# A linear recurrence run between half chunks of its own gate projection, and an opening without the filter network

**Profiler page.** One profiled execution on the slowest core, in us unless ns is written; L12 is line 12 of the kernel. 1 busy time (PEld: TensorE's weight loads), 2 busy tenths in 40 slices (PEclk: granted clock), 3 DMA queues, 4 the chain that ended last, 5 costly groups with the idle time before them and its releaser, 6 DMA issues. The chain is left out here.

```text
span 2942.1 us, 53275 instructions
## 1 busy us (share of the span) xinstructions
PE 2823.3 (96%) x21514; PEld 2666.7 (91%) x21514; DVE 1572.1 (53%) x1842; ACT 1147.6 (39%) x1312; POOL 72.1 (2%) x63
## 2 busy tenths in 40 slices
PE   6999989999999999999999998889999999999998
PEld 6999987799998887999999996459999999999998
DVE  6445554556444455566664444546665555554443
ACT  4343443234334354443344444014444444443332
POOL 1000002001000000010000000000010000000000
PEclk8999997699999999999999999899999999999999
DMA  5555540054544332555555553104555555555553
GB/s 175 173 174 175 171 136 1 23 178 157 176 164 144 129 102 71 179 184 187 180 178 185 186 185 93 36 0 165 194 168 189 186 179 184 193 186 185 181 182 126
DMA packets 123693, 445.86 MB, mean 152 GB/s; under 512 B 13594, under 2 KB 15925, under 8 KB 123440
## 3 DMA queue, kind: packets, MB, share of 16 engines
q1 hardware_dynamic: 122208, 438.82, 44.9%
q0 software_dynamic: 1360, 5.27, 0.5%
HBM read 441.94 MB, written 2.10 MB: 151 GB/s over the span
## 5 line engine op out<-in xcount | busy, mean ns | idle before, releaser
L1479 PE MATMUL PS<-XH,hi 128*128 128x256 f32 (+1 forms) x5408 | 1539.6, 285 | 51.5 <-DVE lo L825 36.8
L1481 PE MATMUL PS<-XH,lo 128*128 128x256 f32 (+1 forms) x5408 | 1534.5, 284 | 0.0
L1480 PE MATMUL PS<-XL,hi 128*128 128x256 f32 (+1 forms) x5408 | 1534.4, 284 | 0.0
L825 DVE TENSOR_TENSOR lo<-raw,hi 128x1024 fp32r<-128x1024 f32 x760 | 937.5, 1247 | 912.6 <-ACT hi L455 901.6
L455 ACT ACTIVATE hi<-raw 128x1024 fp32r<-128x1024 f32 x760 | 796.2, 1057 | 1074.8 <-PE PS L1481 1047.6
L1479 PEld LDWEIGHTS PS<-XH,hi 128*128 128x128 f32 x5408 | 1024.5, 189 | 57.5 <-issue 35.4
L1480 PEld LDWEIGHTS PS<-XL,hi 128*128 128x128 f32 x5408 | 1024.9, 190 | 0.0
L1481 PEld LDWEIGHTS PS<-XH,lo 128*128 128x128 f32 x5408 | 1023.6, 189 | 0.0
L1479 PE MATMUL PS<-GH,hi 128*128 128x256 f32 x704 | 199.2, 283 | 0.0
L1481 PE MATMUL PS<-GH,lo 128*128 128x256 f32 x704 | 199.2, 283 | 0.0
L1480 PE MATMUL PS<-GL,hi 128*128 128x256 f32 x704 | 199.2, 283 | 0.0
(11 more groups left out here) (316 smaller groups left out, 1684.6 us busy)
## 6 DMA issues: line engine op xcount, KB each, us to landing
raw<-stream SPq DMA_DIRECT2D x828, 512.0 KB, 3.7
H<-h_in SPq DMA_DIRECT2D x4, 544.0 KB, 8.2
y_win<-windows POOLq DMA_DIRECT2D x2, 1024.0 KB, 6.0
out<-H SPq DMA_DIRECT2D x4, 512.0 KB, 3.5
dftm<-dft POOLq DMA_DIRECT2D x1, 1024.0 KB, 5.9
w<-w POOLq DMA_DIRECT2D x2, 512.0 KB, 6.5
ml_m<-mask_ml POOLq DMA_DIRECT2D x1, 512.0 KB, 3.9
a_m<-masks_a POOLq DMA_DIRECT2D x1, 272.0 KB, 7.4
```

The source lines that it names most:

```text
L825: dve.tensor_tensor(lo[s][:, :], raw[s][:, :], hi[s][:, :].bitcast(F32), ALU.subtract)\
L1479: pe.matmul(PS[:, bank, 0:n], w_hi, x_hi, start=start, stop=False)
L1480: pe.matmul(PS[:, bank, 0:n], w_hi, x_lo, start=False, stop=False)
L1481: return pe.matmul(PS[:, bank, 0:n], w_lo, x_hi, start=False, stop=stop)
```

**Timings so far.**

| | before |
|---|---|
| time, median of 3 (range) | 2942.3 us (2937.93 to 2949.98) |
| profiled execution | 2943.84 us, span 2942.1 us |
| mean granted TensorE clock | 0.967 |
| TensorE matmul busy | 2823.3 us (96%) |
| VectorE busy | 1572.1 us (53%) |
| ScalarE busy | 1147.6 us (39%) |
| GpSimd busy | 72.1 us (2%) |

**Computes.**

```python
def hgrn2_mix(h, g_norm, w_in, g_out, w_out, lb):
    u = rms_norm(h, g_norm) @ w_in          # 2048 x 8192: q, f, i, z
    ...
    q = jax.nn.silu(q).astype(jnp.float32)
    fg = lb + (1.0 - lb) * jax.nn.sigmoid(f.astype(jnp.float32))
    logf = jnp.log(fg)
    k = 1.0 - fg
    v = i.astype(jnp.float32)
    ...
    b = jnp.cumsum(logf, axis=3)            # chunks of 64 tokens, 16 heads
    q_intra = q * jnp.exp(b - b_mid)
    k_intra = k * jnp.exp(b_mid - b)
    A = jnp.where(causal, jnp.einsum('bhntd,bhnsd->bhnts', q_intra, k_intra), 0.0)
    o_intra = jnp.einsum('bhnts,bhnse->bhnte', A, v)
    dS = jnp.einsum('bhnsd,bhnse->bhnde', k * jnp.exp(b_last - b), v)
    ...                                     # S_prev: scan over the chunks
    o_inter = jnp.einsum('bhntd,bhnde->bhnte', q * jnp.exp(b), S_prev)
    o = o_intra + o_inter
    o = rms_norm(o, g_out)                  # for each head
    return (o * jax.nn.silu(z)) @ w_out

def hyena_filters(L, w1, b1, f1, w2, b2, f2, w3):   # second block
    ...
    h = jnp.sin(f1.astype(f32) * (z @ w1.astype(f32) + b1.astype(f32)))
    h = jnp.sin(f2.astype(f32) * (h @ w2.astype(f32) + b2.astype(f32)))
    h = h @ w3.astype(f32)
    ...
```

**Change tried.** The z columns leave `a_in`, which keeps six pairs, and become `a_z`: 16 tiles of 128 columns, two chunks each, summed in one bank per tile (`columns`). A unit is half a chunk, 12 matmuls of 128 x 272. Eight units stand ahead of the recurrence; the other 56 are dealt out between the parts of the heads' work, four for each of the first eight heads and three for the others, as `A_PLAN` says. The transposes of a head get one bank each where they had two, and a head's scratch has two buffers where it had four. The sum of squares of a head is a product with a matrix of ones, so the sum stands on all partitions at once; its inverse root is exp(-0.5 ln(.)), in groups of four heads, and norm, gate and split follow inside the loop or between the first chunks of `a_out`. In the opening, the filter network is taken out and runs among the key heads of the second mixer's projection `b_in`; the squares are folded by three additions on VectorE rather than four on GpSimd, and summed by four matmuls after chunk 6. The log of the forget gate and its running sums follow each group of v's pairs. Below, `@@` lines name the engine's program.

```diff
@@ plan, products @@
+A_PLAN = HeadPlan(8, [(2, 2)] * 8 + [(2, 1)] * 8)
-    p["a_in"] = Product(8, 8, 0, T)
+    p["a_in"] = Product(6, 8, 0, T)
+    p["a_z"] = Columns(HEADS, 0, T)
@@ gpsimd @@
-            fold_squares(0, AB, T)
...
@@ scalar @@
+            def a_square(k):
+                return lambda: squares(k, AV, 0, T)
+            def a_last_squares():
+                squares(2, AV, 0, T)
-            a_early[6] = a_squares
-            a_early[7] = lambda: filter_sine(0)
-            def a_mid():
-                filter_sine(1)
+            a_early[2] = a_square(0)
+            a_early[4] = a_square(1)
+            a_early[6] = a_last_squares
...
+            def with_log(p, gg):
+                quarter = 2 * (p - 4) + gg
+                act.wait_ge(S("a_forget"), 4 * quarter + 4)
+                act.activation(AB[:, 4 * quarter:4 * quarter + 4, :], AF[:, 4 * quarter:4 * quarter + 4, :],
+                               ACT.Ln).then_inc(S("a_log"), 1)
...
+            def a_out_copy(h):
+                act.wait_ge(S("a_o"), h + 1)
+                act.activation(AF[:, h, :], PS[:, 7, 0:T], ACT.Square).then_inc(S("a_oe"), 1)
+                act.activation(AQ[:, h, :], PS[:, 7, 0:T], ACT.Copy).then_inc(S("a_oe"), 1)
+            def a_variance(h):
+                act.wait_ge(S("a_osum"), h + 1)
+                act.activation(AF[:, h, :], PS[:, 5, 0:T], ACT.Copy).then_inc(S("a_var"), 1)
+            def a_silu(g):
+                act.wait_ge(S("a_zout"), 4 * g + 4)
+                act.activation(a_gates(g), a_gates(g), ACT.Silu).then_inc(S("a_gate"), 1)
+            def a_inverse(g):
+                act.wait_ge(S("a_var"), 4 * g + 4)
+                v = AF[:, 4 * g:4 * g + 4, :]
+                own(act.activation(v, v, ACT.Ln, bias=eps_t[:, :], scale=1.0 / P))
+                act.activation(v, v, ACT.Exp, scale=-0.5).then_inc(S("a_inv"), 1)
+            def a_split(g):
+                act.wait_ge(S("a_gated"), g + 1)
+                act.activation(XH[:, 4 * g:4 * g + 4, :], AQ[:, 4 * g:4 * g + 4, :], ACT.Copy)\
+            q = prod["a_z"]
+            for k in range(RING):
+                if k == RING - 1:
+                    tail()
+                prep(q.c0 + k)
+            act.wait_ge(S("a_summed"), HEADS)
+            own(act.activation(dec[:, :, :], AB[:, :, 15::64], ACT.Exp), "a_decay", 1)
+            a_exps(0)
+            for k in A_PLAN.first_preps:
+                prep(q.c0 + k)
+            for i in range(HEADS):
+                s = i % 2
+                if i + 1 < HEADS:
+                    a_exps(i + 1)
+                act.wait_ge(S("a_vt"), i + 1)
+                if i >= 2:
+                    act.wait_ge(S("a_o"), i - 1)
+                act.activation(a_VT[s][:, 0:256], PS[:, 0, 128:384], ACT.Copy).then_inc(S("a_v"), 1)
+                act.activation(a_VT[s][0:16, 256:384], PS[0:16, 0, 0:128], ACT.Copy).then_inc(S("a_v"), 1)
+                for k in A_PLAN.prepared[i][0]:
+                    prep(q.c0 + k)
+                if i >= 3:
+                    a_variance(i - 3)
+                for k in A_PLAN.prepared[i][1]:
+                    prep(q.c0 + k)
+                if i >= 2:
+                    a_out_copy(i - 2)
+                if i >= 6 and i % 4 == 2:
+                    a_inverse(i // 4 - 1)
+                if i >= 4 and i % 4 == 0:
+                    a_silu(i // 4 - 1)
+            def a_last():
+                act.wait_ge(chunk_used, prod["a_out"].c0 + RING)
+                a_split(0)
+                a_variance(HEADS - 3)
+                a_out_copy(HEADS - 2)
+                a_split(1)
+            def a_rest():
+                a_variance(HEADS - 2)
+                a_out_copy(HEADS - 1)
+                a_silu(3)
+                a_split(2)
+            def a_end():
+                a_variance(HEADS - 1)
+                a_inverse(3)
+            follow(act, prod["a_out"], chunk, lambda: None, [(2, nothing)],
+                   early={3: a_last, 4: a_rest, 5: a_end, 6: lambda: a_split(3)})
...
+                if k in (8, 14):
+                    filter_sine(k // 14)
@@ vector @@
+            def a_fold(k):
+                dve.wait_ge(S("squares"), k + 1)
+                t = AV[:, 0:4, :]
+                own(dve.tensor_tensor(t, t, AV[:, 4 * k:4 * k + 4, :], ALU.add), "squares_summed", k)
+            def a_fold_rest():
+                a_fold(2)
+                a_fold(3)
             a_early = {c: a_piece(k) for k, c in enumerate((0, 1, 3, 5))}
-            a_early[6] = lambda: filter_argument(0)
-            def a_mid():
-                filter_argument(1)
+            a_early[6] = lambda: a_fold(1)
+            a_early[7] = a_fold_rest
...
+                if tile >= 4:
+                    dve.wait_ge(S("a_vt"), tile - 3)
+                dve.tensor_tensor(a_gate(tile), PS[:, 1 + 2 * (tile % 2), 0:T], small[:, 1, 0:T], ALU.mult)\
+                    .then_inc(S("a_zout"), 1)
+            def a_finish(g):
+                dve.wait_ge(S("a_inv"), g + 1)
+                for h in range(4 * g, 4 * g + 4):
+                    own_last(dve.scalar_tensor_tensor(out=AQ[:, h, :], in0=AQ[:, h, :], scalar=pc("a_out_norm", h),
+                                                      in1=AF[:, h, :], op0=ALU.mult, op1=ALU.mult))
                 own_wait()
-                a_diffs(0)
-                a_intra(0)
...
+                dve.wait_ge(S("a_gate"), g + 1)
+                dst = AQ[:, 4 * g:4 * g + 4, :]
+                dve.tensor_tensor(dst, dst, a_gates(g), ALU.mult).then_inc(S("a_gated"), 1)
+            def a_split(g):
+                lo_piece("a_out", g, AQ[:, 4 * g:4 * g + 4, :], T)
+            q = prod["a_z"]
+            for k in range(RING):
+                if k == RING - 1:
+                    tail()
+                prep(q.c0 + k)
+            for s in range(2):
+                own_last(dve.memset(a_AM[s][:, :], 0.0))
+            own_wait()
+            a_diffs(0)
+            for k in A_PLAN.first_preps:
+                prep(q.c0 + k)
+            a_intra(0)
+            for i in range(HEADS):
+                if i + 1 < HEADS:
+                    a_diffs(i + 1)
+                for tile in A_PLAN.tiles_at(i, 0):
+                    a_gate_out(tile)
+                for k in A_PLAN.prepared[i][0]:
+                    prep(q.c0 + k)
+                a_key_copy(i)
+                a_masked(i)
+                if i + 1 < HEADS:
+                    a_intra(i + 1)
+                if i >= 1:
+                    a_states(i - 1)
+                for tile in A_PLAN.tiles_at(i, 1):
+                    a_gate_out(tile)
+                for k in A_PLAN.prepared[i][1]:
+                    prep(q.c0 + k)
+                if i >= 7 and i % 4 == 3:
+                    a_finish(i // 4 - 1)
+            def a_end():
+                a_finish(3)
+            tail = follow(dve, prod["a_out"], chunk, lambda: None, [(2, residual(prod["a_out"], "kv_norm", AB, 0, T))],
+                          early={3: a_last, 4: lambda: a_split(2), 5: a_end, 6: lambda: a_split(3)})
...
@@ tensor @@
-                squares_sum(0, AB, T)
-                pe.wait_ge(S("f_arg"), 2)
-            product(prod["a_in"], between={3: filter_layer_1, 7: filter_layer_2})
...
+            def squares_sum_first():
+                pe.wait_ge(S("consts_landed"), 16)
+                pe.wait_ge(S("squares_summed"), 3)
+                for k in range(4):
+                    ins = pe.matmul(PS[:, sum_bank[0], 0:T], ones, AV[:, k, :], start=k == 0, stop=k == 3)
+                ins.then_inc(S("sum_ready"), 1)
+            product(prod["a_in"], between={6: squares_sum_first, 7: lambda: pe.wait_ge(S("rms_ready"), 1)})
...
+            def a_norms(h):
+                pe.wait_ge(S("a_oe"), 2 * (h + 1))
+                if h >= 1:
+                    pe.wait_ge(S("a_var"), h)
+                pe.matmul(PS[:, 5, 0:T], ones, AF[:, h, :], start=True, stop=True).then_inc(S("a_osum"), 1)
+            def a_gate_units(first, n):
+                for u in range(first, first + n):
+                    chunk = u // 2
+                    tile = chunk // 2
+                    if u % 4 == 0 and tile >= 2:
+                        pe.wait_ge(S("a_zout"), tile - 1)
+                    columns(q, chunk, 1 + 2 * (tile % 2), 0, range(4 * (u % 2), 4 * (u % 2) + 4))
+                return first + n
+            pe.wait_ge(bank_free[0], q.use0[0] + 1)
+            done = a_gate_units(0, A_PLAN.prologue)
+            pe.wait_ge(bank_free[1], q.use0[1] + 1)
+            for i in range(HEADS):
+                a_turn(i)
+                done = a_gate_units(done, A_PLAN.fills[i][0])
+                if i >= 1:
+                    a_states(i - 1)
+                if i >= 3:
+                    a_norms(i - 3)
+                done = a_gate_units(done, A_PLAN.fills[i][1])
+                if i >= 2:
+                    a_outputs(i - 2)
+            a_states(HEADS - 1)
```

(201 more changed lines are left out.)

125 lines of the change are left out of this document (28 added, 97 removed).

**Outcome.** The edit hardly moved the run time (-0.22%).

The changed kernel takes 2936.72 us (median of 9 runs, 2934.13 to 2938.32) against 2942.3 us; the ratio is 0.9978, 95% interval [0.9968, 0.9988]. It is faster, but by 6 us, where 69 were forecast.

The account below looks back on a forecast made before the run. TensorE was taken to bound the kernel, losing time where it waits or runs at the low clock: 2942 - 19 (opening) - 52 (recurrence) + 2 (network) = 2873 us, 8 times in 10 between 2856 and 2896 us.

Parts of the forecast that it names:

- The opening, 19 us: Up to chunk 7: without the network and with three VectorE folds, it ends 18 us earlier; with a clock dip, 19 us off.
- The recurrence, 100 us in place of 152: Last z group to output projection: 86 us of work at full clock plus two 6 us head chains; 52 us off.
- VectorE's load in a head: In the recurrence: about 4 us of recurrence work and two low parts of 1.2 stay below TensorE's 11 us.
- The rival of the prediction: Recurrence: heads chained in order, 5 us more each, 180 us in place of 152, about 2953 us; chance of slower 0.02.
- The second mixer as evidence: Second mixer, already interleaved this way: TensorE busy for all of 20 us at clock 1.00, supporting the recurrence's full-clock estimate.
- The network's later cost, 2 us: Second mixer: the filter network's steps there give back 2 us.

**Why the prediction was wrong.**

**The main cause.** The kernel keeps two buffers for a head's transposed values and two for its masked attention. The change left them at two, and dealt the preparation of the z columns' weights between the heads in such an order that refilling a buffer became what all engines wait for: ScalarE's copy for head i needs the outputs of head i-2, TensorE makes these last in head i, and the preparation of the weights and the copy of the keys stand in line behind it. With a third buffer for each and nothing else changed, the kernel took 2876.5 us in place of 2936.7, a head 11.5 us in place of 17.5. That is 60 us, where forecast and result differ by 64.

**The opening, 19 us: right in size, its cause shown only in part.** The prediction said that the sine arguments on VectorE hold up chunk 6 and the next group. In the changed kernel v is done 19.8 us earlier. With the opening alone the kernel took 2927.8 us, 0.9941 [0.9922, 0.996] of the time before; the 17 us that were forecast for it, 19 less 2 for the network's later place, lie within that interval, and the whole change is slower than this part of it. But the arguments alone were not that slow. In the kernel before, one step of the first argument took 2.53 us and the next three 6.69 us, while GpSimd folded the squares, from 27.44 to 36.65 us. VectorE's and GpSimd's timelines:

```profile
27.67 2.53 DVE L904 TENSOR_SCALAR f_t<-f_t 64x256 f32<-64x256 f32 x1
30.23 6.69 DVE L906 SCALAR_TENSOR_TENSOR f_t<-f_t 64x256 f32<-64x256 f32 x3
...
47.65 0.28 DVE L904 TENSOR_SCALAR f_t<-f_t 64x256 f32<-64x256 f32 x1
47.97 1.32 DVE L906 SCALAR_TENSOR_TENSOR f_t<-f_t 64x256 f32<-64x256 f32 x3
```

```profile
27.44 5.13 POOL L403 TENSOR_TENSOR AB<-AB 128x1088 f32<-128x1088 f32 x2 [23.80 <-ACT AB L478]
32.65 2.54 POOL L407 TENSOR_TENSOR AB<-AB 128x1088 f32<-128x1088 f32 x1
35.26 1.39 POOL L410 TENSOR_TENSOR AB<-AB 128x544 f32<-128x544 f32 x1
```

The same steps of the second argument, with GpSimd idle, took 0.28 and 1.32 us. The change took away the network and GpSimd's folds at once, and no run separates the two.

**The recurrence, 100 us in place of 152: the step that failed.** The prediction put the stretch from the last z group to the output projection at 100 us, on the ground that VectorE's load in a head stays below TensorE's 11 us. The work of TensorE was added up well: a head of four units takes 11.5 us and one of three 10.0 once nothing blocks it, and with a third buffer for each, the stretch from the last v to the output projection's first residual takes 225.2 us in place of 274.6: 49 us off where 52 were forecast. The step from work to time was wrong. VectorE's load was compared with TensorE's period and found smaller, which it is (37.8 us of a stretch of 88.5, and 53.1 of 88.5 once nothing blocks it), but a queue that is half empty can still be late with each item. In the changed kernel the stretch from the last v to that residual became 12.4 us longer, not 52 shorter. The chain through the queues was not followed: which copy waits for which read, when TensorE makes that read, and what stands behind the copy. The wait could be seen ahead of the change, in the groups of the kernel before (the last field: idle time of ScalarE ahead of this line, and what ended it):

```profile
L567 ACT ACTIVATE a_VT<-PS 128x256 f32<-128x256 f32 x16 | 6.1, 382 | 38.1 <-PE PS L1619 38.1
```

ScalarE stood there for 38.1 us over 16 heads, for the same outputs. TensorE did not wait for that copy once in the kernel before, and was busy for 120 of 131 us; no weights were in ScalarE's queue then, and the change put them behind the copy.

**The queue's order is most of it.** With the weights of a head's first units merely moved ahead of the blocked copy, buffers as in the change, the kernel took 2891.1 us. ScalarE still stood 59.3 us ahead of that copy over all heads (89.6 in the changed kernel) and TensorE waited for it just as long, 9.1 us, but the low parts and the copy of the keys were no longer behind it, and TensorE's wait for the keys fell from 20.9 to 0.8 us. The Trainium skill, PSUM — Partial Sum Buffer, section "Engine vs sequencer instructions", states that the queues of ScalarE and VectorE are strictly first in, first out. The trace agrees: in the changed kernel the high part, which needs nothing of the copy, starts at 371.39 us, just behind the copy's second half at 371.24 us.

**The clock doubled the price.** The waits themselves are 0.68 + 2.32 + 0.23 = 3.2 us a head; the head is 17.52 - 11.53 = 6.0 us longer. The other 2.8 us are work behind the gap at the lower level of 1.2 GHz: from 376.42 to 379.97 us the granted clock was 0.50 and matmuls start 0.23 us apart rather than 0.126, which makes 1.8 us; the rest lies in the transposes of the keys and the attention product just ahead of them. The granted clock over five heads was 0.80, and 1.00 when the waits were gone.

**The rival of the prediction had the chain, not the reason.** It said that single buffers, two scratch tiles and ScalarE's table loads would chain the heads at 5 us each, 80 us in all. The chain came, at 6 us in a head of four units and 1 to 6 us in one of three: 56 us over the 16 heads (221.2 us from the first head's transposes to the last one's, and 165.2 without the chain). But with one bank for each transpose, two scratch tiles and all table loads in place, the heads take 11.5 us as soon as the values and the masked attention have three buffers. It was given too small a chance because it was looked for among the things that the change altered.

**The second mixer as evidence: too weak.** The prediction leaned on 20 us of the second mixer, where attention between projection chunks keeps TensorE busy at the full clock. That stretch showed only that a loop of this kind can run at a clock of 1.00, not that this one's queues would allow it. **The network's later cost, 2 us: about right.** The stretch of the second mixer that now holds the network takes 72.1 us in the changed kernel in place of 70.5.

**What to carry to other kernels.**

Before filling the gaps of a loop with other work, list for each buffer the last reader and its place in the period: a buffer that is refilled in head i and last read at the end of head i from head i-2 needs three copies, not two. Then read each queue in order, and keep what the filler needs ahead of any copy that waits for the slowest reader. A large idle time ahead of a line on an engine off the path is a debt: it falls due when something that matters is put behind that line.

**What was not expected of the hardware.**

Waits of 3.2 us in a head cost nearly as much again in clock: five heads ran at 0.80 with TensorE busy for 69.65 of 88.5 us, and at 1.00 with 86.84. The low clock was not a property of the mixture of full and split products. Short waits brought little of it: with the weights moved ahead of the copy, TensorE still waited about 0.7 us in each head for the values, and the clock between 371.5 and 460 us was 0.96.

The inverse root as exp(-0.5 ln(.)) loads ScalarE's tables twice for each group of four heads. ScalarE's timeline of the changed kernel near the end of the recurrence:

```profile
538.98 1.28 ACT L589 ACT_TABLE_LOAD   x1
540.27 1.21 ACT L589 ACTIVATE AF<-AF,eps_t 128x1088 f32<-128x1088 f32 x1
541.50 1.28 ACT L590 ACT_TABLE_LOAD   x1
542.79 1.11 ACT L590 ACTIVATE AF<-AF 128x1088 f32<-128x1088 f32 x1
```

The Trainium skill, ScalarE: Activation LUTs, section "Table sets: the hidden batching unit", counts one load for ln followed by exp, as one set holds both; this trace shows one ahead of each, 1.28 us apiece, so here the measurement decides. Within the loop they lie off the path: with all of them in place the loop ran without the waits. The last group's lie behind the loop, and there TensorE waits 2.05 us, at 581.21 us, for a low part that stands in VectorE's queue behind this group's norm, which waits for the exp.
